# Attention on one core: the order of turnings and scores in TensorE's instruction stream

## The chip, the cores and the metric

The kernel runs on one core of a Trainium2 chip. The metric is the device time of one execution in microseconds, as the median of several runs. The profile is one further execution, recorded by the hardware profiler.

## The reference, cut to what matters

The program is one layer of a hybrid encoder for a prompt of 2048 tokens and a sample of 32 tokens: modulation, a projection, a gated delta rule, stick-breaking attention, an output projection, routing, 32 experts of which each token takes two, and a final combination. Only the attention is touched. For one block of 128 queries and one head of width 64 it computes:

```python
z = jnp.einsum('bqhd,bkhd->bhqk', q, k) * (SB_HEAD_DIM ** -0.5)
earlier = k_pos[None, :] < q_pos[:, None]
log_keep = jnp.where(earlier, jax.nn.log_sigmoid(-z), 0.0)
log_w = jax.nn.log_sigmoid(z) + lax.cumsum(log_keep, axis=3, reverse=True) - log_keep
a = jnp.where(earlier, jnp.exp(log_w), 0.0)
return jnp.einsum('bhqk,bkhd->bqhd', a, v)
```

In words: each score gives a share to take (sigmoid of z) and a share to keep (sigmoid of -z). Going backward over the keys, the weight of a key is what all nearer keys have kept, times what it takes. There are 8 heads and 16 blocks of prompt queries, and one block for the sample.

## The kernel before, in words

The stages follow one another, each in a block of its own: projection, delta rule, attention (`sticks`, from L1432), output projection and routing, experts, combination. Each engine runs its own list of instructions in order, and semaphores tie the lists together. The order of the attention's work is written out by hand in five such lists.

A turn is one block of queries (17 turns: the sample first, then 16 of the prompt). Its keys are walked in groups of at most four blocks of 128, the nearest group first. Heads are taken in pairs. An item is one turn, one group and one pair of heads; there are 164 items, and 112 of them have four blocks, that is 512 columns for each head. Turn t has t blocks of keys, so turns 4 to 7 have one full group, turns 8 to 11 two, turns 12 to 15 three and turn 16 four; the rest of a turn is one group of one to three blocks. A group has four items, one for each pair of heads. The two heads of an item are called e = 0 and e = 1.

What an item goes through, with the helper on each engine:

- PE, `score` (L1562): the scores of both heads into PSUM, one matmul for each head, in two passes each (L1573). There are two score buffers, so the scores of item i wait for both scans of item i - 2. At the first item of a turn they also wait for the turn's queries, which SP loads (L1523).
- ACT, `taking` and `keeping` (L1633, L1627): two sigmoids for each head (L1638, L1631). The text calls the first one of an item the squash.
- DVE, `walk` (L1687): one scan over the keys for each head, a running product from the last key backward (L1700). In every other group a one-column copy stands before it.
- POOL, `weights` (L1750): the product of scan and first sigmoid for each head (L1756), the attention weights A. There are three buffers of it.
- PE, `turn_over` (L1576): transposes A block by block, up to four for each head (L1582). It waits for POOL's product of that head, and for the copy out of PSUM of the item before.
- DVE and ACT, `take` (L1703, L1640): the copies of the turned weights to SBUF, e = 0 on DVE (L1708), e = 1 on ACT (L1645).
- PE, `weigh` (L1585): the matmuls of values with turned weights, added up in PSUM over the turn (L1596).

At the end of a turn its sums are closed in the next turn's first items: ACT copies them (`take_sums`, L1647), PE turns them back (`turn_back`, L1601), ACT squares them (L1658), DVE sums the squares (L1713), POOL takes roots (L1763), DVE multiplies (L1725), POOL multiplies by the gain (L1768), and SP stores the result (L1527). ACT's part stands at the turn's last item plus 3 and plus 4, DVE's and POOL's at plus 5 and plus 6. In SP's list the store of turn t stands between the query loads of turn t + 2 and turn t + 3 (L1535).

The order on the other engines: ACT does all four sigmoids of item i, then copies e = 1 of item i - 1. DVE does both scans of item i, then copies e = 0 of item i - 1. POOL does the two products of item i. On PE the list is:

```python
score(0)
for i in range(N + 2):
    if i + 1 < N:
        score(i + 1)
    if 0 <= i - 1 < N:
        turn_over(i - 1, 0)
        turn_over(i - 1, 1)
    if i - 2 >= 0:
        weigh(i - 2)
    for turn in range(TURNS):
        if min(last_item[turn] + 3, N + 1) == i:
            turn_back(turn)
```

Of the kernel before, what the change touches and what calls it, by code (L numbers as in the profile page):

```python
# [1431 lines left out]
def sticks(nc, g):  # L1432
# [24 lines left out]
    def rows_of(turn):  # L1457
        return NEW if turn == 0 else P
# [16 lines left out]
    N = len(items)  # L1475
# [3 lines left out]
    def after(eng, sem, count):  # L1479

        if count > 0:
            eng.wait_ge(sem, count)

    with ExitStack() as life:
# [27 lines left out]
        with nc.Block() as block:  # L1512
# [40 lines left out]
            @block.tensor  # L1553
            def _(pe):
                pe.wait_ge(s_past, 16)
                for j in range(PAIRS):
                    tr = nc.tensor.transpose(TR[0][:, j, :], past[:, j * P:(j + 1) * P], g.ident[:])
                tr.then_inc(s_turned, 1)
                pe.wait_ge(s_ready, 1)
                pe.wait_ge(s_new, 48)  # L1560

                def score(i):  # L1562
                    turn, gi, j, first, blocks = items[i]
                    n, W = rows_of(turn), blocks * P
                    if i == first_item[turn]:
                        pe.wait_ge(s_q[turn % 2], (turn // 2 + 1) * 16)
                        if turn == 1:
                            pe.wait_ge(s_kv, 32 * g.TILES)
                    for e in range(2):
                        after(pe, s_scan[e], i - 1)  # L1570
                    for e in range(2):
                        half = slice(e * DD, (e + 1) * DD)
                        nc.tensor.matmul(Z[i % 2][e][0:n, 0:W], q_in[turn % 2][half, j, 0:n], KT[half, j, first * P:first * P + W],  # L1573
                                         start=True, stop=True, tile_position=(e * DD, 0)).then_inc(s_z[e], 1)

                def turn_over(i, e):  # L1576
                    turn, gi, j, first, blocks = items[i]
                    n = rows_of(turn)
                    pe.wait_ge(s_a[e], i + 1)
                    after(pe, s_ev[e], i)  # L1580
                    for k in range(blocks):
                        tr = nc.tensor.transpose(TR[e][:, k, 0:n], A[i % 3][e][0:n, k * P:(k + 1) * P], g.ident[0:n, 0:n])  # L1582
                    tr.then_inc(s_t[e], 1)

                def weigh(i):  # L1585
                    turn, gi, j, first, blocks = items[i]
                    n, b = rows_of(turn), turn % 2
                    for e in range(2):
                        pe.wait_ge(s_ev[e], i + 1)
                    if i == first_item[turn] and turn >= 2:  # L1590

                        pe.wait_ge(end_dve.sem, end_dve(turn - 2, "o_n"))
                    for k in range(blocks):
                        for e in range(2):
                            head = 2 * j + e
                            mm = nc.tensor.matmul(acc[b][e * DD:(e + 1) * DD, j, 0:n], V[:, first + k, head * DD:(head + 1) * DD],  # L1596
                                                  AT[i % 2][e][:, k * P:k * P + n], start=(i == first_item[turn] and k == 0), stop=True,
                                                  skip_group_check=True, tile_position=(0, e * DD))
                    mm.then_inc(s_v, 1)

                def turn_back(turn):  # L1601

                    n, b = rows_of(turn), turn % 2
                    pe.wait_ge(s_accT, turn + 1)
                    for j in range(PAIRS):
                        tr = nc.tensor.transpose(acc[b][0:n, j, :], accT[:, j, 0:n], g.ident[:])
                    tr.then_inc(s_fin, 1)

                score(0)
                for i in range(N + 2):  # L1610
                    if i + 1 < N:
                        score(i + 1)
                    if 0 <= i - 1 < N:
                        turn_over(i - 1, 0)
                        turn_over(i - 1, 1)
                    if i - 2 >= 0:
                        weigh(i - 2)
                    for turn in range(TURNS):
                        if min(last_item[turn] + 3, N + 1) == i:
                            turn_back(turn)  # L1620
# [1011 lines left out]
```

## Time and profile before

| | us |
|---|---|
| median of 3 runs | 3637.53 |
| lowest and highest of them | 3633.9, 3638.46 |
| the profiled execution's own time | 3636.29 |
| its span, first to last instruction | 3634.5 |
| attention within it | about 1640 to 2182 |

Times in the profile are microseconds from the span's start. PE is TensorE's matmuls and PEld its weight loads; DVE, ACT, POOL and SP are VectorE, ScalarE, GpSimd and SyncE. A row of the timeline gives start, length, engine, line, operation, the tiles it writes and reads, and in brackets how long the engine idled before it and what ended that. Consecutive instructions of one line are merged, with their count behind an x; one that began before the window asked for is shown from where its group begins. Names are the program's without the buffer number: a_z are scores and the kept shares, a_A the taken shares and then the weights, a_prod the scan's result, a_tr the turned weights in PSUM, a_AT their copy, a_acc the sums, a_qin the queries.

### The profile page before, as it was taken

How to read it: one execution, taken by the hardware profiler on the slowest of the kernel's cores; microseconds unless marked ns; L12 is line 12 of the kernel's file. 1: busy time of each engine (PE TensorE's matmuls, PEld its weight loads, DVE VectorE, ACT ScalarE, POOL GpSimd, SP SyncE). 2: the span in 40 equal slices, each digit the busy share in tenths (PEclk: the TensorE clock that was granted, in tenths of full speed). 3: DMA queues.
4: the chain of work that ended last, by engine and by line, in shares of the span. 5: the costliest groups of instructions: out<-in, count | busy, mean ns of one | idle time of the engine just before them, and what ended most of it. 6: DMA issues, size and time to landing. Idle time of an engine off the chain costs nothing. (4 is left out here: it accounts for less than half of the span.)

```text
span 3634.5 us, 59791 instructions
## 1 busy us (share of the span) xinstructions
PE 3195.7 (88%) x22007; PEld 2102.1 (58%) x22008; DVE 1364.3 (38%) x2646; ACT 900.5 (25%) x1913; POOL 798.1 (22%) x826
## 2 busy tenths in 40 slices
PE   7999999899688888887989988995899999899950
PEld 3454454577477777774555554553666666566630
DVE  2303112131155665656889883224111111011126
ACT  1111111111111111115778772221111111011111
POOL 0000000000133333325777660000000000000024
PEclk9999999999889999997999999997999999999985
DMA  8121222101113222221000022335667768936358
GB/s 319 64 83 60 71 81 81 50 34 48 39 48 113 75 99 89 75 97 40 25 13 16 10 96 96 115 115 197 237 255 264 270 229 336 377 131 239 134 169 300
DMA packets 240665, 471.51 MB, mean 130 GB/s; under 512 B 20298, under 2 KB 79378, under 8 KB 240546
## 3 DMA queue, kind: packets, MB, share of 16 engines
q1 hardware_dynamic: 185224, 345.67, 26.9%
q10 hardware_dynamic: 43548, 85.72, 6.5%
q0 software_dynamic: 11776, 38.58, 3.2%
q8 instruction: 71, 1.16, 0.1%
q14 instruction: 46, 0.38, 0.0%
HBM read 354.76 MB, written 115.15 MB: 129 GB/s over the span
## 5 line engine op out<-in xcount | busy, mean ns | idle before, releaser
L601 PE MATMUL p_pm<-hT,w_in 128*128 128x512 f32 (+1 forms) x1600 | 569.4, 517 | 9.7 <-issue 8.1
L601 PEld LDWEIGHTS p_pm<-hT,w_in 128*128 128x128 f32 x1600 | 304.7, 191 | 269.0 <-issue 242.0
L1756 POOL TENSOR_TENSOR a_A<-a_prod,a_A 128x512 f32<-128x512 f32 (+4 forms) x328 | 331.6, 1024 | 152.8 <-DVE a_prod L1700 148.0
L2414 DVE TENSOR_TENSOR e_h_<-e_sg,e_pu 128x128 f32<-128x128 f32 x162 | 46.7, 288 | 801.5 <-PE e_pu L2304 801.5
L2304 PE MATMUL e_pg<-e_wg,e_xT 128*64 128x256 f32 x2592 | 300.5, 385 | 18.5 <-DMA e_wu<-in_w_up 17.5
L2304 PE MATMUL e_pu<-e_wu,e_xT 128*64 128x128 f32 x5184 | 296.7, 273 | 0.0
L2316 PE MATMUL e_py<-e_wd,e_hT 128*64 128x512 f32 x1296 | 296.0, 598 | 0.0
L2304 PEld LDWEIGHTS e_pu<-e_wu,e_xT 128*64 128x64 f32 x5184 | 288.6, 137 | 11.7
L2289 POOL DMA_INDIRECT e_x_<-h_d,e_idx_ x82 | 77.9, 949 | 905.7 <-DVE e_idx_ L2405 859.3
L2304 PEld LDWEIGHTS e_pg<-e_wg,e_xT 128*64 128x64 f32 x2592 | 188.9, 139 | 151.6 <-issue 70.5
L1880 PE MATMUL x_po_<-w_out,x_mT 128*128 128x512 f32 (+1 forms) x544 | 243.2, 601 | 7.7 <-ACT x_mT L1923 7.7
L611 PE MATMUL p_pm<-w_in,hT 128*128 128x260 f32 (+3 forms) x816 | 239.5, 453 | 0.0
L1573 PE MATMUL a_z<-keysT,a_qin 64*128 64x512 f32 (+4 forms) x656 | 171.5, 599 | 46.4 <-DVE a_prod L1700 37.0
L1700 DVE TENSOR_TENSOR_SCAN a_prod<-a_z,a_prod,a_fresh 128x512 f32<-128x512 f32 (+3 forms) x192 | 200.4, 1074 | 26.4 <-ACT a_z L1631 25.0
L611 PEld LDWEIGHTS p_pm<-w_in,hT 128*128 128x128 f32 (+1 forms) x816 | 150.4, 186 | 82.5 <-issue 64.5
L1582 PEld LDWEIGHTS a_tr<-ident,a_A 128*128 128x128 f32 (+1 forms) x1104 | 122.5, 146 | 115.9 <-issue 92.0
L1117 PE MATMUL d_p<-d_T,d_LT 128*128 128x128 f32 (+1 forms) x816 | 131.8, 303 | 52.1 <-DVE d_T L1252 37.1
L1638 ACT ACTIVATE a_A<-a_z 128x512 f32<-128x512 f32 (+4 forms) x328 | 174.1, 531 | 1.3 <-PE a_z L1573 1.2
L2316 PEld LDWEIGHTS e_py<-e_wd,e_hT 128*64 128x64 f32 x1296 | 85.7, 136 | 152.5 <-issue 152.3
L1880 PEld LDWEIGHTS x_po_<-w_out,x_mT 128*128 128x128 f32 (+1 forms) x544 | 98.5, 186 | 130.1 <-issue 119.3
L1631 ACT ACTIVATE a_z<-a_z 128x512 f32<-128x512 f32 (+4 forms) x328 | 168.5, 514 | 10.4
L1582 PE MATMUL a_tr<-ident,a_A 128*128 128x128 f32 (+1 forms) x1104 | 167.2, 290 | 3.5 <-DVE a_AT L1708 1.8
(328 smaller groups left out, 4206.8 us busy)
## 6 DMA issues: line engine op xcount, KB each, us to landing
e_wg<-in_w_gate SPq DMA_DIRECT2D x32, 2048.0 KB, 9.6
e_wu<-in_w_up SPq DMA_DIRECT2D x32, 2048.0 KB, 15.2
e_wd<-in_w_down SPq DMA_DIRECT2D x32, 2048.0 KB, 17.6
y_d<-d_zero SPq DMA_DIRECT2D x16, 1536.0 KB
y_d<-e_y_ ACTq DMA_DIRECT2D x162, 128.0 KB, 4.9
w_later<-in_w_ada SPq DMA_DIRECT2D x16, 1024.0 KB, 5.5
w_in<-in_w_in SPq DMA_DIRECT2D x6, 2048.0 KB, 20.0
conv_d<-conv_out ACTq DMA_DIRECT2D x48, 256.0 KB, 2.0
```

The source lines that it names most:

```text
L601: mm = nc.tensor.matmul(out[:, 0:n], w[:, k, col:col + P], hT[:, k, a:a + n], start=(k == 0), stop=(k == KT - 1))
L611: mm = nc.tensor.matmul(out[0:n, 0:size], hT[:, k, t * P:t * P + n], w[:, k, col:col + size], start=(k == 0), stop=(k == KT - 1))
L1117: mm = nc.tensor.matmul(P1[half][0:n, h, 0:n], LT[0:n, h, 0:n], T[0:n, h, 0:n], start=True, stop=True)
L1573: nc.tensor.matmul(Z[i % 2][e][0:n, 0:W], q_in[turn % 2][half, j, 0:n], KT[half, j, first * P:first * P + W], start=True, stop=True, tile_ ...
L1582: tr = nc.tensor.transpose(TR[e][:, k, 0:n], A[i % 3][e][0:n, k * P:(k + 1) * P], g.ident[0:n, 0:n])
L1631: nc.scalar.activation(keep[i % 2][e][0:n, 0:W], Z[i % 2][e][0:n, 0:W], ACT.Sigmoid, scale=-SCALE).then_inc(s_keep[e], 1)
L1638: nc.scalar.activation(beta[i % 3][e][0:n, 0:W], Z[i % 2][e][0:n, 0:W], ACT.Sigmoid, scale=SCALE).then_inc(s_beta[e], 1)
L1700: V3.tensor_tensor_scan(backward(prod[0:n, head, left:right]), backward(keep[i % 2][e][0:n, 0:W]), backward(fresh[0:n, 0:W] if gi else fre ...
L1756: G_.tensor_tensor(A[i % 3][e][0:n, 0:W], prod[0:n, head, left + 1:right + 1], beta[i % 3][e][0:n, 0:W], ALU.mult).then_inc(s_a[e], 1)
L1880: mm = nc.tensor.matmul(p_o[0:n, c * 512:(c + 1) * 512], mT[:, k, 0:n], w[:, k, c * 512:(c + 1) * 512], start=(k == 0), stop=(k == KT - 1))
L2304: mm = nc.tensor.matmul(out[c * RB:(c + 1) * RB, 0:n], lhs, w[:, c * HF + col:c * HF + col + n], start=start, stop=stop, tile_position=(0, ...
L2316: mm = nc.tensor.matmul(p_y[c * RB:(c + 1) * RB, :], hT[:, f % HFT, f // HFT, :], wd[:, buf, f, c * HD:(c + 1) * HD], start=(f == 0), stop ...
```

## The change

In PE's list the two turnings of item i - 1 stand ahead of the scores of item i + 1, and no longer behind them. The weighing of item i - 2 and the turning back stay where they are. Nothing else is changed: the same instructions, the same waits on each, the same buffers, and the lists of the other engines as before.

```diff
                 score(0)
                 for i in range(N + 2):
-                    if i + 1 < N:
-                        score(i + 1)
                     if 0 <= i - 1 < N:
                         turn_over(i - 1, 0)
                         turn_over(i - 1, 1)
+                    if i + 1 < N:
+                        score(i + 1)
                     if i - 2 >= 0:
                         weigh(i - 2)
```

## Rows read from the trace of the kernel before

**Rows 1.** The page: its span.
```profile
span 3634.5 us, 59791 instructions
```

**Rows 2.** Windows: attention; length, then busy time of PE, PEld, DVE, ACT, POOL (instructions), clock, DMA.
```profile
1645.00:2175.00 530.00, 478.37 (x3997) 300.61 (x3997) 446.47 (x660) 409.09 (x852) 376.26 (x360) 0.95 0.10 32
```

**Rows 3.** Waits from 1645 to 2175: who waited for whom, total us, times, longest.
```profile
ACT a_AT L1645 <- PE a_tr L1582: 106.8, 135, 4.1
...
PE a_z L1573 <- DVE a_prod L1700: 37.0, 60, 1.9
...
PEld a_tr L1582 <- POOL a_A L1756: 22.5, 43, 1.1
```

**Rows 4.** Timeline of all engines, 2094.9 to 2102.9 (turn 15, full items).
```profile
2095.06 1.13 PE L1573 MATMUL a_z<-keysT,a_qin 64*128 64x512 f32 x4
...
2097.12 1.27 DVE L1700 TENSOR_TENSOR_SCAN a_prod<-a_z,a_prod,a_fresh 128x512 f32<-128x512 f32 x1
...
2098.54 1.13 PE L1573 MATMUL a_z<-keysT,a_qin 64*128 64x512 f32 x4 [0.30 <-DVE a_prod L1700]
...
2098.99 1.28 DVE L1700 TENSOR_TENSOR_SCAN a_prod<-a_z,a_prod,a_fresh 128x512 f32<-128x512 f32 x1
...
2099.60 1.09 PE L1582 MATMUL a_tr<-ident,a_A 128*128 128x128 f32 x8
...
2100.73 0.59 ACT L1645 COPY a_AT<-a_tr 128x512 f32<-128x512 f32 x1 [0.66 <-PE a_tr L1582]
2101.21 0.60 ACT L1638 ACTIVATE a_A<-a_z 128x512 f32<-128x512 f32 x1
...
2101.65 1.13 PE L1573 MATMUL a_z<-keysT,a_qin 64*128 64x512 f32 x4
...
2102.46 1.28 DVE L1700 TENSOR_TENSOR_SCAN a_prod<-a_z,a_prod,a_fresh 128x512 f32<-128x512 f32 x1 [0.32 <-ACT a_z L1631]
```

**Rows 5.** Timeline of POOL alone: the second product of an even and of an odd item.
```profile
2098.48 1.09 POOL L1756 TENSOR_TENSOR a_A<-a_prod,a_A 128x512 f32<-128x512 f32 x1
...
2101.59 1.27 POOL L1756 TENSOR_TENSOR a_A<-a_prod,a_A 128x512 f32<-128x512 f32 x1
```

**Rows 6.** Timeline of POOL and of PE where the second head's turnings waited.
```profile
2058.07 1.27 POOL L1756 TENSOR_TENSOR a_A<-a_prod,a_A 128x512 f32<-128x512 f32 x1
...
2059.98 0.55 PE L1596 MATMUL a_acc<-a_AT,values 128*64 128x128 f32 x6
```

**Rows 7.** Timeline of DVE and POOL: turn 12's last scan, turn 13's sixth item.
```profile
1965.49 1.27 DVE L1700 TENSOR_TENSOR_SCAN a_prod<-a_z,a_prod,a_fresh 128x512 f32<-128x512 f32 x1
...
1967.72 2.37 DVE L1700 TENSOR_TENSOR_SCAN a_prod<-a_z,a_fresh 128x512 f32<-128x512 f32 x2 [0.36 <-ACT a_z L1631]
...
1984.72 0.67 DVE L1713 TENSOR_REDUCE a_oss<-a_accT 128x8 f32<-128x512 f32 x1
...
1985.54 2.46 DVE L1700 TENSOR_TENSOR_SCAN a_prod<-a_z,a_prod,a_fresh 128x512 f32<-128x512 f32 x2
...
1988.34 1.28 POOL L1756 TENSOR_TENSOR a_A<-a_prod,a_A 128x512 f32<-128x512 f32 x1
```

**Rows 8.** Timeline around the first item of turn 4 (SPq is SP's queue).
```profile
1690.93 1.13 PE L1573 MATMUL a_z<-keysT,a_qin 64*128 64x512 f32 x4 [2.33 <-DMA a_qin<-qk_d]
...
1691.99 1.54 PE L1582 MATMUL a_tr<-ident,a_A 128*128 128x128 f32 x6
...
1694.43 0.60 ACT L1638 ACTIVATE a_A<-a_z 128x512 f32<-128x512 f32 x1
...
1703.39 1.28 POOL L1768 TENSOR_TENSOR a_og<-a_og,a_gainb 128x512 f32<-128x512 f32 x1
...
1705.15 0.38 SPq L1523 DMA_DIRECT2D a_qin<-qk_d  x1
```

**Rows 9.** Window at half clock and the scores that begin it (turn 10's third item).
```profile
1852.50:1855.80 3.30, 3.30 (x11) 1.80 (x12) 2.46 (x4) 0.89 (x2) 3.09 (x3) 0.50 0.00 0
...
1852.44 2.08 PE L1573 MATMUL a_z<-keysT,a_qin 64*128 64x512 f32 x4 [1.79 <-DVE a_prod L1700]
```

## The prediction, made before the change was run

> **What bounds the kernel now.** I read the page's span first, then the attention stretch by windows, its waits, and its timeline item by item. Attention takes some 540 of the 3634.5 us, and in it no engine is alone at the limit: PE is busy 478 of 530 us, DVE 446, ACT 409, POOL 376 [rows 1, 2]. The longest wait of an engine that later holds others is ACT's copy of the second head's turned weights behind PE's turnings, 106.8 us in 135 waits; PE itself waits 37.0 us for scans [rows 3].
>
> So the time must be a loop through several engines, and the timeline shows it. Take an item of four key blocks, the common case (112 of 164). Its second scan ends at 2097.12 + 1.27 = 2098.39. Call that T. PE starts the scores of the item two on at 2098.54 (T + 0.15). The turnings of the first item follow at T + 1.21, because they stand behind the scores. ACT copies the second head's turned weights at T + 2.34, and only then, in its own order, squashes the new scores (T + 2.82). The scan that needs them starts at T + 4.07, and two scans later the loop closes at T + 6.59. PE's score starts of every second item are indeed 2101.65 - 2095.06 = 6.59 apart [rows 4]. That is 3.295 us an item, while PE has 1.06 us of scores and 2.05 of turning and weighing (2098.54, 2099.60, 2101.65), 3.11 in all, and DVE, with two scans and a copy, comes near that. What the reader should see: the scores are early, but nobody uses the time, since ACT waits for the turning behind them.
>
> **The change, step by step.** It removes and adds no instruction and no DMA; SP's and POOL's queues are untouched. On PE it puts the eight turnings of an item before the four score matmuls, and so puts POOL's product, which the turnings need, between T and the scores.
>
> *The product.* POOL's second product starts about 0.09 after T and lasts 1.09 in items of even number and 1.27 in odd ones [rows 4, 5], so it ends at T + 1.18 or T + 1.36. Today the second head's turnings start at T + 1.70, so the product is hidden. Under the new order it isn't.
>
> *From the product to the scores.* Where the turnings did wait for the product, PE's next work began 0.64 after the product's end (2058.07 + 1.27 = 2059.34 to 2059.98) [rows 6]. The scores' four matmuls last 1.13 together [rows 4]. The two heads run side by side, so the first head is ready only about 0.02 before the second. ACT starts some 0.04 after its releaser, as it does behind the turnings (2099.60 + 1.09 to 2100.73). The squash therefore starts at T + 1.18 + 0.64 + 1.11 + 0.04 = T + 2.97 in even items and T + 3.15 in odd ones, against T + 2.82 now. The copy behind the turnings is done by then and costs nothing. The loops become 6.74 and 6.92. They share every engine's queue, so the slower sets both: 3.46 an item, **0.165 us slower** than 3.295. PE's 3.11 stays below that.
>
> *How many items pay.* At the start of each turn other work rules in both orders: ACT's two closing passes, PE's turning back, and DVE's sum and norm. Today the end of one turn's last scan (1965.49 + 1.27) and the end of the sixth item of the next (1985.54 + 2.46) lie 21.24 us apart [rows 7]. The new order, item by item, counted from the first of these ends, with 1.79 from a second product's end to the squash (0.64 + 1.11 + 0.04), 1.25 from the squash to the scan (2102.46 - 2101.21), and 2.37 for two scans in a first group:
> - Item 1 could scan at once; DVE's copy ends at 0.60, the scans at 2.97.
> - Item 2: the product of the last item ends at 1.36; squash 3.15, scan 4.40, end 6.8.
> - Item 3: item 1's turnings come PE's 3.11 behind those of the last item, so the squash is at 6.26; scan 7.5, end 9.9.
> - Item 4: item 2's product ends at 8.1; squash 9.9, scan 11.2, end 13.6.
> - Item 5: item 3's turnings come 3.11 and the turning back (some 0.45) behind item 2's; squash 13.5, scan 14.7, two longer scans, end 17.2.
> - Item 6: it is ready sooner than DVE, which does a copy (0.60, from 2098.39 to 2098.99) and the sum (1984.72 to 1985.54, 0.82); scan 18.6, end 21.1.
>
> No difference, then. The seventh item is held by DVE's norm. The eighth waits for the sixth's product, which POOL's roots make late (today it ends at 1988.34 + 1.28, T + 1.62 [rows 7]): squash 21.1 + 1.62 + 1.79 = 24.5, end 28.2, where today's loop would give 21.1 + 6.6 = 27.7. It pays 0.48. Each later full item pays 0.165. Turns 8 to 11 (two items past the sixth) pay 0.48 each, turns 12 to 15 (six items) 0.48 + 4 x 0.165 = 1.14, turn 16 (ten) 1.8. With some 0.3 for each of the three turns that end in items of three blocks: 1.9 + 4.6 + 1.8 + 0.9 = **9.2 us lost**.
>
> *Late queries.* At turns 3, 4 and 5 the scores wait for a DMA, and there the new order gains. For turn 4 PE gets the queries at 1690.93, runs the scores, then the turnings held behind them (1691.99 + 1.54 = 1693.53), and ACT, behind its copy and its squares, begins the squash at 1694.43. Those turnings waited for nothing of their own. In the new order the turnings come first, in PE's wait, and the squash starts 1.16 after the queries, at 1692.09: 2.3 us sooner, and the scan with it [rows 8]. The next item gains 1.2 instead, since PE has as much to do before its scores as today (now the weighing and the turnings of the item between), and only the wait for the copy goes. The load of the next turn's queries stands in SP's queue behind a store that waits for POOL's gains (1703.39, load at 1705.15), two items on, so it moves too. Working both items through each time, the landing for turn 4 comes 1.6 us sooner, that for turn 5 another 1.85, and after it 2.6 stay, with 0.2 from the turns before: **6.2 us gained**. Bounds: 3 if the scores of the second item after each landing still run at half clock, 9 if the first item's full gain is kept every time.
>
> *Clock.* In attention TensorE's granted clock falls to 0.50 (1.2 GHz of 2.4) in short stretches; one begins with the scores at 1852.44, after PE had idled 1.79 us behind one-block items, and makes them 2.08 long in place of 1.13 [rows 9]. There are three such places (turns 5, 9, 13). In the new order PE idles there too, before the turnings, so I leave them in: nothing in the sum. If they went, each would give back some 1.5.
>
> *Sum.* The profiled execution took 3636.29 for a span of 3634.5; 3636.3 + 9.2 - 6.2 = 3639.3. It lies 1.2 under the median of the runs, 3637.53, so the median I expect is **3640.5 us**. A measurement of this kernel can tell about 0.2%, 7.3 us, from no change; this is inside.
>
> A rule of the Trainium skill bears on the largest term. The row first: the 1.09 product (2098.48) runs beside the scan at 2098.99, and is the shorter of the two [rows 4, 5]. The Trainium skill, "SBUF — State Buffer", section Who interferes with whom, says that GpSimd and VectorE share one port pair under a lock held for a whole instruction, but that a VectorE instruction with at most one SBUF input outside the two-port modes never takes it; the scan reads its other input from PSUM. By that rule the product keeps its length when DVE is busier, and the sum is the one above; if the lock held against scans, it would be the second rival's time. The trace agrees with the rule so far.
>
> **The rivals.** *1. Forecast:* the losses in the long turns and the gains at the late queries nearly cancel. For it: every term stands in rows. Against it: it is a difference of two terms.
>
> *2. POOL becomes the engine that everything waits for; slower.* The place is the second head's product, now between T and the scores in every item. The point from which it decides is its end: from T + 1.03 on the new order loses. If products end near T + 1.6 throughout, as today behind POOL's roots, the loops are 7.18, 3.59 an item, and the loss grows by 0.295/0.165 to some 16 us; with the early gain at 6 the time is 3647.5. With the early gain at its lower bound and the loss as forecast it is 3643.7. For it: nothing covers the product after T any more. Against it: the product lengths are steady.
>
> *3. The clock stays up; faster.* If turnings done while PE waits keep the granted clock at 1.00 in five short stretches (two behind late queries, three behind one-block items), each worth 1.5 to 2 us, the sum loses some 8 more: 3632. With the early gain at 9 as well, 3629. For it: the stretches follow PE's idle time. Against it: the idle time before the one-block boundary remains.
>
> *4. The order on PE is without effect,* because ACT or DVE holds the pipeline anyway: 3637.5. Against it: the squash follows the copy behind the turnings directly in row after row.
>
> **How the numbers follow.** Forecast 0.55, rival 2 0.23, rival 3 0.15, rival 4 0.07. The range reaches from 3630 (most of rival 3) to 3650 (rival 2 with a smaller early gain). Slower by over 0.2% needs more than 3644.8: most of rival 2 and the upper edge of the forecast, 0.27. Faster by over 0.2% needs less than 3630.3: part of rival 3 and a steady term that I have mis-sized, 0.12. Within 0.2%: 0.61.
>
> **What would show it.** In the late turns the score starts of every second item should be 6.9 apart, PE's wait should be named as POOL's product before the turnings (22.5 us today [rows 3]) and be far larger, and PE's wait for scans before scores should be gone. ACT's squash should follow the scores, no longer the copy. At turns 4 and 5 the squash should start some 1.2 to 1.4 us after the queries land. The forecast is wrong if the late turns keep 6.6 or less, if the product lengthens, or if the 0.50 stretches change in number.

## The result and the profile after

| | before | after |
|---|---|---|
| median of 17 runs each, us | 3636.89 | 3643.89 |
| lowest and highest | 3632.29, 3638.9 | 3640.66, 3647.71 |
| ratio, 95% interval | | 1.002 (1.0012 to 1.0027) |
| the profiled execution's own time | 3636.29 | 3645.44 |

The new order is 7.0 us slower, with an interval of 4.4 to 9.8 that leaves out nought. This is just under the 7.3 us that I had called no difference. The forecast was 3640.5 in a range of 3630 to 3650. The page's span and the window over attention, with the columns of [rows 1, 2]:

```profile
span 3643.7 us, 59791 instructions
...
1645.00:2175.00 530.00, 480.18 (x3961) 289.83 (x3962) 442.26 (x656) 418.08 (x849) 373.24 (x358) 0.97 0.10 33
```

Every engine is about as busy as before. What changed is who waits for whom, in the waits from 1645 to 2175:

```profile
DVE a_prod L1700 <- ACT a_z L1631: 87.3, 107, 6.8
PEld a_tr L1582 <- POOL a_A L1756: 72.3, 142, 2.5
ACT a_A L1638 <- PE a_z L1573: 51.8, 108, 1.4
ACT a_AT L1645 <- PE a_tr L1582: 44.2, 71, 2.1
...
PE a_tr L1582 <- DVE a_AT L1708: 23.5, 50, 1.4
PE a_tr L1582 <- POOL a_A L1756: 18.2, 40, 1.9
```

Read them against [rows 3]. ACT's wait for the turnings fell from 106.8 us to 44.2, and PE's wait of 37.0 for scans ahead of the scores is gone. In their place PE's weight loads wait 72.3 for POOL's products (22.5 before), and ACT waits 51.8 for scores. One wait was exchanged for another, further up the same loop. The timeline of full items in turn 15, as [rows 4, 5]:

```profile
2099.35 1.13 PE L1573 MATMUL a_z<-keysT,a_qin 64*128 64x512 f32 x4
...
2099.54 1.27 DVE L1700 TENSOR_TENSOR_SCAN a_prod<-a_z,a_prod,a_fresh 128x512 f32<-128x512 f32 x1
2099.66 2.33 POOL L1756 TENSOR_TENSOR a_A<-a_prod,a_A 128x512 f32<-128x512 f32 x2 [0.95 <-DVE a_prod L1700]
...
2101.54 1.15 PE L1582 MATMUL a_tr<-ident,a_A 128*128 128x128 f32 x8
...
2102.63 1.13 PE L1573 MATMUL a_z<-keysT,a_qin 64*128 64x512 f32 x4
2102.75 0.59 ACT L1645 COPY a_AT<-a_tr 128x512 f32<-128x512 f32 x1
...
2103.11 2.51 POOL L1756 TENSOR_TENSOR a_A<-a_prod,a_A 128x512 f32<-128x512 f32 x2 [1.13 <-DVE a_prod L1700]
...
2103.79 0.60 ACT L1638 ACTIVATE a_A<-a_z 128x512 f32<-128x512 f32 x1 [0.45 <-PE a_z L1573]
...
2105.00 1.33 PE L1582 MATMUL a_tr<-ident,a_A 128*128 128x128 f32 x8 [0.22 <-DVE a_AT L1708]
...
2105.67 0.42 PEld L1582 LDWEIGHTS a_tr<-ident,a_A 128*128 128x128 f32 x4 [0.29 <-POOL a_A L1756]
...
2106.26 1.13 PE L1573 MATMUL a_z<-keysT,a_qin 64*128 64x512 f32 x4
```

T is 2099.54 + 1.27 = 2100.81. The second product ends at 2099.66 + 2.33 = 2101.99 (T + 1.18), the scores start at T + 1.82, the squash at T + 2.98, and ACT's copy, started at 2102.75, is done by then. Scores two items apart are 2106.26 - 2099.35 = 6.91 apart. At the first item of turn 4, as [rows 8]:

```profile
1690.26 1.13 PE L1573 MATMUL a_z<-keysT,a_qin 64*128 64x512 f32 x4 [1.11 <-DMA a_qin<-qk_d]
...
1691.42 0.60 ACT L1638 ACTIVATE a_A<-a_z 128x512 f32<-128x512 f32 x1 [1.26 <-PE a_z L1573]
...
1702.13 0.38 SPq L1523 DMA_DIRECT2D a_qin<-qk_d  x1
```

The squash comes 1.16 after the queries, where it took 3.5 (1690.93 to 1694.43), and the load for turn 5 is issued at 1702.13 in place of 1705.15. Counted from the end of turn 0, which lies 1.95 later in this trace, that is 5.0 sooner.

To add up, I take the end of each turn's last scan in both traces. For turns 0 and 16 these are, before:

```profile
1653.12 1.35 DVE L1700 TENSOR_TENSOR_SCAN a_prod<-a_z,a_fresh 32x256 f32<-32x256 f32 x2
...
2171.10 2.46 DVE L1700 TENSOR_TENSOR_SCAN a_prod<-a_z,a_prod,a_fresh 128x512 f32<-128x512 f32 x2
```

And after:

```profile
1655.07 1.35 DVE L1700 TENSOR_TENSOR_SCAN a_prod<-a_z,a_fresh 32x256 f32<-32x256 f32 x2
...
2176.05 2.46 DVE L1700 TENSOR_TENSOR_SCAN a_prod<-a_z,a_prod,a_fresh 128x512 f32<-128x512 f32 x2 [0.81 <-ACT a_z L1631]
```

Counted from the end of turn 0 (1654.47 before, 1656.42 after), turns 1 to 5 end 7.7 us sooner, turns 6 to 16 then lose 10.7, and turn 16 ends 3.0 later. The profiled spans differ by 9.2; the other 6.2 lies outside these turns.

### The profile page after: what moved, and what is told of

It reads as the page before. It is cut to its first block and busy times, and to the rows that moved or that the text cites. A ratio compares the mean times of both kernels' runs of the same rounds, so it can differ in the third digit from the quotient of the medians.

```text
span 3643.7 us, 59791 instructions
## 1 busy us (share of the span) xinstructions
PE 3203.3 (88%) x22007; PEld 2095.9 (58%) x22008; DVE 1363.8 (37%) x2646; ACT 910.7 (25%) x1913; POOL 798.1 (22%) x826
## 3 DMA queue, kind: packets, MB, share of 16 engines
q8 instruction: 71, 1.16, 0.1%
## 5 line engine op out<-in xcount | busy, mean ns | idle before, releaser
L1582 PE MATMUL a_tr<-ident,a_A 128*128 128x128 f32 (+1 forms) x1104 | 178.7, 288 | 46.5 <-DVE a_AT L1708 25.0
L1638 ACT ACTIVATE a_A<-a_z 128x512 f32<-128x512 f32 (+4 forms) x328 | 173.3, 528 | 53.0 <-PE a_z L1573 51.8
L1596 PEld LDWEIGHTS a_acc<-a_AT,values 128*64 128x64 f32 x2208 | 118.4, 138 | 104.7 <-issue 98.7
```

The source lines that it names most:

```text
L1638: nc.scalar.activation(beta[i % 3][e][0:n, 0:W], Z[i % 2][e][0:n, 0:W], ACT.Sigmoid, scale=SCALE).then_inc(s_beta[e], 1)
```

## The experiments

All times are medians of 4 to 11 runs beside the kernel before on the same chip (its medians there 3635.7 to 3637.9). "Turns 1 to 16" is the change of that stretch against the trace of before, 519.1 us. "Even products" are those of a scan buffer with longer rows; in the "divided order" the first head's turnings stand ahead of the scores and the second head's behind them.

| run | us | ratio to before (95%) | turns 1 to 16 |
|---|---|---|---|
| new order up to turn 5 | 3629.56 | 0.9979 (0.9970 to 0.9988) | -8.0 |
| new order from turn 6 on | 3650.42 | 1.0035 (1.0021 to 1.0048) | +10.2 |
| new order at four items | 3630.63 | 0.9982 (0.9973 to 0.9991) | -7.8 |
| new order, even products | 3635.52 | 0.9993 (0.9984 to 1.0002) | -5.8 |
| order before, even products | 3636.16 | 0.999 (0.9981 to 1.0) | -1.0 |
| divided order | 3669.45 | 1.0095 (1.0080 to 1.0111) | +28.5 |
| order before, ACT's copy moved | 3598.14 | 0.9897 (0.9882 to 0.9912) | -40.5 |
| new order, ACT's copy moved | 3664.41 | 1.0081 (1.0068 to 1.0095) | +25.3 |
| divided, DVE's copy between scans | 3664.73 | 1.0077 (1.0063 to 1.0090) | +25.2 |
| divided, copies exchanged | 3614.87 | 0.9936 (0.9922 to 0.9949) | -24.5 |
| ACT's copy moved, four items | 3595.24 | 0.9885 (0.9869 to 0.9900) | -42.6 |
| the same, even products | 3592.65 | 0.9878 (0.9863 to 0.9893) | -44.6 |

### The two halves of the change

The theory was a gain up to turn 5 and a loss from turn 6 on; the main rival, that attention's order is not what moved the time. The first kernel, against before:

```diff
+                    first = i + 1 < N and items[i + 1][0] <= 5
-                    if i + 1 < N:
+                    if i + 1 < N and not first:
                         score(i + 1)
                     if 0 <= i - 1 < N:
                         turn_over(i - 1, 0)
                         turn_over(i - 1, 1)
+                    if i + 1 < N and first:
+                        score(i + 1)
```

> The turnings stand ahead of the scores only up to turn 5; from turn 6 on the order is the one before. If the change gains at the late queries and loses in the steady loop, only the gain is left: the prediction's term was 6.2 us (3 to 9), and the two traces give 7.7 for turns 2 to 5, so 3629 to 3631 against 3636.9 before. The second scan of turn 5's last item should end some 7 us sooner against the start of attention than before, and that lead should still stand at the end of turn 16. Rival: the early gain is no gain of the order, because the pipeline or the next query load gives it back; then 3636 to 3638.

The second has `first = i + 1 >= N or items[i + 1][0] > 5`.

> The other half: the order before up to turn 5, the turnings ahead of the scores from turn 6 on. If the steady loop and the turn starts are what loses, the whole loss stands alone: 9.2 us by the prediction's term, 10.7 by the two traces (turns 6 to 16), so 3646 to 3648 against 3636.9. In the late turns the scores of every second item are 6.9 apart. Rival: attention's net is only 3.7 us in the two traces and the rest of the 7 us lies in other stages; then the two halves need not add up, and this one stays at 3640 to 3642.

They took 3629.56 and 3650.42. By the ratios the halves are -7.6 us and +12.7, together +5; the whole change is +7.0, and their intervals reach 3 to 5 us either way. In the traces -8.0 and +10.2 add up to +2.2 beside the whole's +3.0. So both halves are real, of opposite sign, and additive as far as this can tell. The lead won up to turn 5 stands to the end: turns 6 to 16 of the first kernel differ from before by 0.5.

The third kernel has the new order only where `items[i + 1][0] in (2, 3, 4, 5) and i + 1 == first_item[items[i + 1][0]]`.

> The new order only at the first items of turns 2 to 5, four places in all, where the scores wait for their queries. If the early gain is that the turnings are done while PE waits for the DMA, it stands with these four alone: 4 to 8 us, 3629 to 3633 against 3636.9. Rival: the gain comes from the order in all items of the early turns, since their pipeline has slack for the product; then at most half of it is left, 3634 to 3637.

It took 3630.63, as much as all items up to turn 5. The early gain is that the turnings are done while PE waits for the DMA, and four items carry it.

### The length of POOL's product

```diff
-        prod = g.sb("a_prod", [P, H, ONE_PAST + 1], at=life)
+        prod = g.sb("a_prod", [P, H, ONE_PAST + 4], at=life)[:, :, 1:ONE_PAST + 2]
```

> The new order with a scan buffer of 1028 columns for each head in place of 1025, begun at its second column, so that every head's product starts at the same place in a group of four columns. If the 1.27 us products are long because of that start, all full products now last 1.09. If POOL's second product is a link of the new loop, the loop of odd items falls from 6.92 to 6.74 as that of even items, some 0.09 an item in the late turns: 3 to 5 us less than the new order's 3643.9, so 3639 to 3641. Rival: the product is not on the loop, or the link is PE's list by itself; then the loops stay at 6.9 and the time at 3644.

> The same scan buffer under the order before. There the turnings of the second head start at T + 1.70, so its product is covered by the scores, with either length: the loop stays at 6.59 and the time at 3637, within 2 us. Rival: the product's length matters for another reason than PE's order (POOL's own queue behind the roots, the free buffers of weights); then this kernel gains as much as it does under the new order, 3 to 5 us.

All products became short. This is POOL's timeline under the new order, with the even and the odd item alike, beside the 2.33 and 2.51 of turn 15 above:

```profile
2097.41 2.33 POOL L1756 TENSOR_TENSOR a_A<-a_prod,a_A 128x512 f32<-128x512 f32 x2 [0.97 <-DVE a_prod L1700]
2100.84 2.32 POOL L1756 TENSOR_TENSOR a_A<-a_prod,a_A 128x512 f32<-128x512 f32 x2 [1.11 <-DVE a_prod L1700]
```

The steady loop fell to 6.73, as expected. The time fell by more: 8.4 us from the change's 3643.89 (8.8 in the traces, 9.8 by the two ratios to before), where I had expected 3 to 5. Under the order before the same edit is worth 1.0 us in the trace, too little for the runs to tell. So the product does lie on the new loop and did not on the old. My count was too small because I had counted the long product in the steady items only (33 x 0.09 = 3). Turn by turn the two traces of the new order differ by 1.7 in turns 6 and 7 (about 1 of it a stretch at half clock), 2.5 in turns 8 to 11 and 4.9 in turns 12 to 16: the items at the start of a turn and those of one to three blocks wait for products too. In turn 13, for one, 0.38 of the difference is there by the sixth item, 0.55 comes in the next six and 0.18 in the last four, which have one block.

In the loop there is nothing more to win by a shorter product. PE, in that kernel:

```profile
2089.26 1.16 PE L1582 MATMUL a_tr<-ident,a_A 128*128 128x128 f32 x8 [0.20 <-DVE a_AT L1708]
2090.35 1.13 PE L1573 MATMUL a_z<-keysT,a_qin 64*128 64x512 f32 x4
```

The turnings of the first head start when DVE has copied the item before, and then run straight into the scores. Behind the product a second wait stands ready.

### ACT's copy

If the old loop was held by ACT, which copies before it squashes, the cure is in ACT's list:

```diff
                 for i in range(N + 2):
-                    if i < N:
-                        for e in range(2):
+                    for e in range(2):
+                        if i < N:
                             taking(i, e)
                             keeping(i, e)
-                    if 0 <= i - 1 < N:
-                        take(i - 1, 1)
+                        if e == 0 and 0 <= i - 2 < N:
+                            take(i - 2, 1)
```

> The order before on PE; on ACT the copy of the second head's turned weights is moved behind the first head's two sigmoids of the next item. If the link from the turnings to the squash is ACT's own order, the squash comes right behind the scores (T + 1.3 in place of T + 2.8), the loop shrinks until DVE or PE is full, 3.15 to 3.2 an item in place of 3.295, and the first items behind late queries gain as under the new order of PE: 10 to 25 us less than 3636.9, so 3612 to 3627. Rival: the copy is what PE and the buffers wait for, so moving it back delays the weighing and the next turnings by the 1.2 us of two sigmoids; then no change or slower, 3637 to 3650.

> The same move on ACT under the new order of PE. There the squash already waits for the scores and not for the copy, so by the theory of the loop nothing is gained in the late turns: product, turnings and scores stay in line, 6.7 to 6.9 for two items, and the time is 3644 within 3 us. Rival: ACT's order is a limit by itself in both orders; then it gains as much here as under the order before.

Under the order before it takes 39.5 us off, more than expected. Its timeline in turn 15, and the window over three items:

```profile
2062.80 1.13 PE L1573 MATMUL a_z<-keysT,a_qin 64*128 64x512 f32 x4
...
2063.96 0.60 ACT L1638 ACTIVATE a_A<-a_z 128x512 f32<-128x512 f32 x1 [0.31 <-PE a_z L1573]
...
2064.28 1.27 DVE L1700 TENSOR_TENSOR_SCAN a_prod<-a_z,a_prod,a_fresh 128x512 f32<-128x512 f32 x1
2064.40 2.33 POOL L1756 TENSOR_TENSOR a_A<-a_prod,a_A 128x512 f32<-128x512 f32 x2 [0.56 <-DVE a_prod L1700]
...
2065.08 0.59 ACT L1645 COPY a_AT<-a_tr 128x512 f32<-128x512 f32 x1
...
2065.47 0.67 DVE L1708 COPY a_AT<-a_tr 128x512 f32<-128x512 f32 x1
...
2065.91 1.13 PE L1573 MATMUL a_z<-keysT,a_qin 64*128 64x512 f32 x4
...
2067.47 2.50 POOL L1756 TENSOR_TENSOR a_A<-a_prod,a_A 128x512 f32<-128x512 f32 x2 [0.74 <-DVE a_prod L1700]
```

```profile
2062.00:2071.20 9.20, 9.20 (x86) 5.91 (x84) 9.20 (x16) 8.13 (x16) 7.10 (x7) 1.00 0.85 331
```

The squash follows the scores at 1.16 (2.67 before, T + 0.15 to T + 2.82). The copy comes after it, and PE and DVE are both busy for 9.20 of 9.20 us. Scores are 3.11 apart, PE's own list. That is the shape to look for: two full engines, and not a circle of waits, are now the bound. Not all of the 40 us is the loop. In this trace the three stretches at half clock in turns 6, 10 and 14 are gone as well; these turns gain 1.3 to 1.6 us more than their neighbours, some 4.5 together.

The prediction weighed one rule here, the port pair that GpSimd and VectorE share. The row: with DVE busy without a gap, POOL's products still take 2.33 and 2.50 us the pair, as before. The Trainium skill, "SBUF — State Buffer", section Who interferes with whom, says that a VectorE instruction with at most one SBUF input outside the two-port modes never takes that pair's lock; the trace agrees.

Under the new order the same move brings 3664.41, 20.5 us over the new order alone, where I had expected nothing. ACT, DVE and PE there:

```profile
2119.20 0.60 ACT L1638 ACTIVATE a_A<-a_z 128x512 f32<-128x512 f32 x1 [0.99 <-PE a_z L1573]
...
2119.82 0.58 ACT L1631 ACTIVATE a_z<-a_z 128x512 f32<-128x512 f32 x1
...
2120.32 0.59 ACT L1645 COPY a_AT<-a_tr 128x512 f32<-128x512 f32 x1
...
2120.80 0.61 ACT L1638 ACTIVATE a_A<-a_z 128x512 f32<-128x512 f32 x1
...
2121.05 0.63 PE L1582 MATMUL a_tr<-ident,a_A 128*128 128x128 f32 x4 [0.17 <-ACT a_AT L1645]
2121.44 0.58 ACT L1631 ACTIVATE a_z<-a_z 128x512 f32<-128x512 f32 x1
...
2122.05 1.28 DVE L1700 TENSOR_TENSOR_SCAN a_prod<-a_z,a_prod,a_fresh 128x512 f32<-128x512 f32 x1 [0.28 <-ACT a_z L1631]
```

I had looked at the squash alone. Here ACT gets its scores late and has no slack: the copy between the two heads' sigmoids pushes back the second scan (0.28 of idle time on DVE), and, done later than before, it also holds PE's next turnings (0.17). The same edit is worth -40 or +20 us, by whether ACT is ahead of the loop or on it.

### The turnings divided

```diff
+                    if 0 <= i - 1 < N:
+                        turn_over(i - 1, 0)
                     if i + 1 < N:
                         score(i + 1)
                     if 0 <= i - 1 < N:
-                        turn_over(i - 1, 0)
                         turn_over(i - 1, 1)
```

> One head's turnings ahead of the scores, the other's behind them. The first head's product ends with the second scan (T + 0.1), so its turnings cost the scores only 0.55: scores at T + 0.7, the second head's turnings at T + 1.8 and ended at T + 2.35, as before at T + 2.30, so ACT's copy and the squash behind it come at T + 2.87 against 2.82. The loop is 6.6 to 6.7, about 1 us more over the late turns, and at the late queries half of the gain is left, 3 us: 3634 to 3636 in all. Rival: anything put between the scans and the scores is paid in full, so the loop is 6.59 + 0.55 and the time some 3645.

This was meant to keep half of the gain for 1 us and cost 31.8. PE's timeline, and the row of its waits (the edit puts lines from there on one further down, so L1709 is L1708 of before):

```profile
2122.88 0.63 PE L1582 MATMUL a_tr<-ident,a_A 128*128 128x128 f32 x4 [0.21 <-DVE a_AT L1709]
2123.43 1.13 PE L1573 MATMUL a_z<-keysT,a_qin 64*128 64x512 f32 x4
2124.49 0.66 PE L1582 MATMUL a_tr<-ident,a_A 128*128 128x128 f32 x4
...
2126.65 0.63 PE L1582 MATMUL a_tr<-ident,a_A 128*128 128x128 f32 x4 [0.47 <-DVE a_AT L1709]
```

```profile
PE a_tr L1582 <- DVE a_AT L1709: 47.8, 86, 1.5
```

A turning waits for two things: the product, and the copy that empties its PSUM tile. I had looked at the product only. DVE copies behind the second scan, until T + 0.58, so the first head's turnings start at T + 0.73 and the scores at T + 1.28. The second head's turnings stand behind these, and the squash behind ACT's copy of them (T + 3.52): a loop of 7.29. Two kernels tested this, by moving DVE's copy between the two scans, and by exchanging the copies:

```diff
                         walk(i, 0)
+                    if 0 <= i - 1 < N:
+                        take(i - 1, 0)
+                    if i < N:
                         walk(i, 1)
-                    if 0 <= i - 1 < N:
-                        take(i - 1, 0)
```

> The divided order of the earlier run (one head's turnings ahead of the scores, the other's behind), and DVE's copy of the first head's turned weights moved from behind the item's two scans to between them. The divided order took 3669 us; its trace shows the first head's turnings starting at T + 0.73, right behind DVE's copy of the item before (T + 0.58), where the product would have let them start at T + 0.1. If that copy is the wait that I missed, the turnings now come ahead of T, the scores start at T + 0.15 to T + 0.2 again and the loop is 6.7 to 6.8 (the copy's 0.6 now lies between the two scans): 3637 to 3645. Rival: the scores are late because PE does four turnings ahead of them, copy or not; then they stay at T + 0.7 or later and the time at 3655 or above.

This one stayed at 3664.73, as its rival said, although in the last full group of turn 15 the trace is what I expected: scores at T + 0.16, loops of 6.77 and 6.94. In the groups ahead of it items take up to 4.2 us, and the turn as a whole is only 1.3 shorter (55.18 for 56.48). The copy between the scans has a price of its own there, which I did not work out; the run alone settles nothing. The exchange, in ACT's list and then in DVE's:

```diff
-                        take(i - 1, 1)
+                        take(i - 1, 0)
...
-                        take(i - 1, 0)
+                        take(i - 1, 1)
```

> The divided order on PE with the two copies exchanged: ACT copies the first head's turned weights, DVE the second head's, each at the place in its list where its copy stood. If the divided order lost because the first head's turnings wait for DVE's copy behind the scans, and because the squash waits for ACT's copy of the turnings behind the scores, both waits are gone: ACT has copied long before T, the first head's turnings start at T + 0.1, the scores at T + 0.7, and the squash follows them at T + 1.8 to T + 1.9. The loop is then full engines (PE 3.1, DVE 3.07 an item), as with ACT's copy moved: 3595 to 3605. Rival: any turnings ahead of the scores are paid in the loop, whoever copies; then the scores stay at T + 1.3 and the time at 3640 or above.

It took 3614.87: 54.6 us less than the divided order by an exchange of two copies, and 22 less than before. That shows the two waits together. How the 54.6 us divide between them stays open: with the first wait alone taken away, in the run before, only 3.3 came back in the trace, and that run has the price of its own. The expected 3595 to 3605 was too low, because PE fills up sooner:

```profile
2076.09 0.66 PE L1582 MATMUL a_tr<-ident,a_A 128*128 128x128 f32 x4
2076.68 1.13 PE L1573 MATMUL a_z<-keysT,a_qin 64*128 64x512 f32 x4
2077.74 0.66 PE L1582 MATMUL a_tr<-ident,a_A 128*128 128x128 f32 x4
2078.33 1.09 PE L1596 MATMUL a_acc<-a_AT,values 128*64 128x128 f32 x16
2079.35 0.66 PE L1582 MATMUL a_tr<-ident,a_A 128*128 128x128 f32 x4
```

No idle time stands beside any of these, and they repeat every 3.26 us, not 3.11: a half of the turnings takes 0.59 twice, where both together took 1.03 (3.11 less 1.06 of scores and 1.02 of weighing).

### What goes together

ACT's copy moved, the new order at the four items, and with it or without it the even products:

> ACT's copy behind the first head's sigmoids (3598 us with PE's order of before) and, on PE, the new order at the first items of turns 2 to 5 alone. The squash is free of the copy already, so at the late queries only PE's turnings behind the first scores still count: 1.1 us at each of turns 3, 4 and 5, less what the query load gives back: 2 to 4 us less than 3598, so 3594 to 3596. Rival: ACT's move has taken the whole early gain, since the squash now follows the scores in both orders; then 3598.

> The same two moves and the scan buffer with the even starts. With ACT's move the steady loop is DVE's (two scans and a copy, 3.07 an item), and POOL's second product is covered by the scores; shorter products count only behind POOL's roots, at the sixth to eighth items of a turn: 0 to 3 us less than the run without, so 3592 to 3596. Rival: the products are on the loop here too; then 0.09 an item or more, 8 to 10 us less.

3595.24 and 3592.65. The last is the best version found, 1.2% under before. Its two smaller terms, some 3 us each, are as expected, but each is inside its own interval.

## Why the prediction held, point by point

- **The loop.** Right to a few hundredths: in the last full items of turn 15 the squash starts at T + 2.97 and T + 3.15, and the loops take 6.73 in even items and 6.92 in odd ones, from a product that nothing covers any more. That the slower loop sets both shows only at the end of turn 16 (6.91). The price holds all the same: items nine to twelve of turns 12 to 15 lose 0.65 together, where 4 x 0.165 was forecast. The run with short products shows that it is the product.
- **How many items pay.** Turns 8 to 16 were to lose 8.9 and lost 7.5 in the trace (1.2 in turns 8 to 11, one stretch at half clock less among it; 5.0 in turns 12 to 15; 1.25 in turn 16). Turns 6 and 7 were to lose 0.3 and lost 3.2. The step that failed is "No difference, then", which I had worked out for the first six items of a long turn and carried to the short turns, whose start differs: already at their first item they are 0.65 and 0.42 behind. In turn 7 about 1.0 of the loss is the clock. In the long turns the same step erred the other way: at the sixth item the new order is 0.05 to 0.4 ahead, and 1.8 in turn 10. The eighth item then pays 0.56 in turns 8 to 15 (forecast 0.48).
- **Late queries.** Right in mechanism, too small in size: the queries of turn 4 come 2.6 us sooner (forecast 1.6), those of turn 5 a further 2.2 (1.85), and after turn 5 7.7 stand (6.2).
- **Clock.** "Left in" was wrong in the places and right in the sum of turns 6 to 16: the stretch at 1852 [rows 9] is gone, and one at 1761 in turn 7 is new. About 1 us each way. In turns 1 to 16 the stretches at half clock went from six (with one in turn 3) to four, which is one of the signs by which the prediction said it would be wrong; the sum hides it.
- **The sum.** In attention the forecast was 9.2 - 6.2 = 3.0, and the traces have 10.7 - 7.7 = 3.0: two errors of 1.5 that cancel, which is luck. The runs say 7.0, and their interval begins at 4.4. Of the 9.2 between the two profiled spans, 1.3 is there before attention begins, 0.6 comes in turn 0, 2.2 between the routing stage and the first expert, and 2.0 behind that. None of these can be laid on the order with one profile of each, and the kernel with the new order throughout and even products has no such 2.2. What the runs have beyond 3 stays open. In eleven of the thirteen kernels set against before, the runs lie 0.8 to 4.0 us above what turns 1 to 16 of their traces say, so part of it may lie in the one trace of before.
- **Rival 2** named the same place as the forecast, but its size is refuted: products did not get longer, and only behind POOL's roots do they end near T + 1.6, where the loops are 7.1 to 7.2. **Rival 4** is refuted by the two halves. Of **rival 3**'s five stretches three went, the two behind the late queries and the one at 1852, and the one at 1761 came. The two early ones may be part of what the early gain has beyond 6.2. Little of it shows in the kernel with four items: it keeps the stretch in turn 4 (granted clock 0.50 from 1689.2 to 1692.5) and leads by 7.3 at the end of turn 5, against 7.4 in the kernel with the new order up to turn 5.

## What to carry to other kernels

When an order on one engine is changed, write down for the moved instruction every semaphore that it waits on, the one that frees its output among them, and the time of each: the divided order lost 32 us to two waits, and one of them was never the last one before. If two engines wait on each other in a circle, look for the wait that can be passed by, as ACT's copy could: moving it took 39.5 us off where moving PE's work moved 7. And an order that pays only where an engine waits for a DMA can be put there alone.

## What the hardware showed that I had not expected

POOL's product of 128x512 takes 1.27 us or 1.09 by where in a row its scan operand starts. With 1025 columns for each head, heads 0, 3, 4 and 7 start at columns that leave 0 or 1 when divided by four, and are slow; with 1028 columns every start leaves 2. The products of the new order and of the same with 1028 columns, least, median and longest in ns:

```profile
L1756 POOL TENSOR_TENSOR a_A<-a_prod,a_A x328: 410/1094/1281, 1649.9 to 2178.6; 128x512 f32<-128x512 f32 x112, 128x128 f32<-128x128 f32 x16, 128x256 f32<-128x256 f32 x16, 128x384 f32<-128x384 f32 x16
```

```profile
L1756 POOL TENSOR_TENSOR a_A<-a_prod,a_A x328: 407/1091/1102, 1648.3 to 2168.1; 128x512 f32<-128x512 f32 x112, 128x128 f32<-128x128 f32 x16, 128x256 f32<-128x256 f32 x16, 128x384 f32<-128x384 f32 x16
```

The longest went from 1281 to 1102. The Trainium skill, "GPSIMD Engine Reference", section Elementwise — side-by-side cycle accounting, gives some 2.6 cycles an element for such an operation, which at its 1.2 GHz is an estimate of 1.11 us for 512 elements; the runs agree for the short products, and no figure there covers the long ones.

The second thing is where half clock falls. In the routing stage, long after attention, the same group of matmuls (L2217), for which PE had waited 13.9 us in both traces, ran at a granted clock of 1.00 before and 0.76 after (1.00 is 2.4 GHz, 0.50 is 1.2 GHz):

```profile
2550.00:2554.00 4.00, 3.62 (x80) 3.23 (x76) 0.68 (x2) 0.00 (x0) 0.00 (x0) 1.00 0.02 4
```

```profile
2555.00:2559.00 4.00, 4.00 (x76) 4.00 (x74) 0.53 (x1) 0.00 (x0) 0.00 (x0) 0.76 0.02 4
```

The first row is before, the second after. These matmuls end 1.1 us later for it. Another 1.1 is lost in the first expert, where the clock is 0.70 before and 0.53 after over 6 us. Together they are the 2.2 us above. The kernel with the new order from turn 6 on shows it too, and none of the eleven others has more than 0.4 there. A difference of a few microseconds between two profiles can lie in a stage that no edit has touched.
